# Moving the copy of the convolution results from VectorE to ScalarE

### What is the reference?

```python
q, k, v, u = mixer_inputs(h, g, w_in)            # u = a * sigmoid(b)
attn = swa_prompt(q, k, v, sinks)                # window 128, softmax with sinks
y = depthwise_conv(u_hist, w_dw)                 # 31 taps, 1024 channels
yf = (y + b_dw)                                  # <- the add that is moved
conv = silu(layer_norm(yf, ln_g, ln_b))
h = h + concat(attn, conv) @ w_out
h = h + relu(rms_norm(h) @ w_up)**2 @ w_down
...
```

### Which lines change?

All 24 copies of convolution results move from VectorE's program to ScalarE's, at the same places of the list; the last chunk's three copies come after ScalarE's copies of `uo`, and on VectorE they vanish from the first two steps of the output projection. The waits go with them. The order on TensorE is untouched.

```diff
+        def act_y(e, c, g):
+            bank, n = PB[(4, 5, 4)[g] if c == 7 else 3], 512 if g < 2 else 128
+            e.wait_ge(s_cm, 3 * c + g + 1)
...
+            e.activation(out=yT[:, c, g * 512:g * 512 + n], in_=bank[:, 0:n], func=AF.Identity,
+                         bias=convp[:, c, 0:1]).then_inc(s_y, 1)
...
             for what, c, tg in MID:
                 if what == "g":
                     act_gate(e, c, tg)
+                elif what == "c":
+                    act_y(e, c, tg)
                 elif what == "h1" and c < NU:
                     act_exp(e, c)
             for half_ in range(2):
...
+            for g in range(3):
+                act_y(e, 7, g)
             act_ln(e, 0, 0)
...
-        def dve_y(e, c, g):
...
-            e.tensor_scalar(yT[:, c, g * 512:g * 512 + n], bank[:, 0:n], convp[:, c, 0:1], None,
-                            op0=ALU.add).then_inc(s_y, 1)
...
-                elif what == "c":
-                    dve_y(e, c, tg)
...
-                if i == 0:
-                    dve_y(e, 7, 0)
-                elif i == 1:
-                    dve_y(e, 7, 1)
-                    dve_y(e, 7, 2)
```

More of the change, by code:

```diff
@@ L747, in act_exp @@
             e.activation(out=esk[a % 4][:], in_=dlt[a % 4][:], func=AF.Exp).then_inc(s_es, 1)
+        def act_y(e, c, g):
+            bank, n = PB[(4, 5, 4)[g] if c == 7 else 3], 512 if g < 2 else 128
+            e.wait_ge(s_cm, 3 * c + g + 1)
+            if c == 0 and g == 0:
+                e.wait_ge(d_convp, 16)
+                e.wait_ge(s_ra, ra_after[-1])
+                e.wait_ge(d_kvo, 34 * 16)
+                e.wait_ge(s_qt, nq)
+            elif c == 4 and g == 0:
+                e.wait_ge(s_sc, 4)
+                e.wait_ge(s_pv, 4)
+            e.activation(out=yT[:, c, g * 512:g * 512 + n], in_=bank[:, 0:n], func=AF.Identity,
+                         bias=convp[:, c, 0:1]).then_inc(s_y, 1)
         def act_ln(e, tg, q):
```

### What does the profiler show before the change?

One profiled execution on the slowest core, in us unless ns is written; L12 is line 12 of the kernel. 1 busy time (PEld: TensorE's weight loads), 2 busy tenths in 40 slices (PEclk: granted clock), 3 DMA queues, 4 the chain that ended last, 5 costly groups with the idle time before them and its releaser, 6 DMA issues.

```text
span 1549.6 us, 24689 instructions; the slowest of 8 cores (1541.3 to 1549.6 us)
## 1 busy us (share of the span) xinstructions
PE 1493.4 (96%) x9180; PEld 789.2 (51%) x9180; DVE 551.3 (36%) x1126; ACT 325.0 (21%) x749; POOL 62.0 (4%) x70
## 2 busy tenths in 40 slices
PE   5999999998999899999999999999999999999997
PEld 2544555554444466544456654446664445665443
DVE  3622677675474722212222222112222112222117
ACT  3632222221544521100011110001110001111222
POOL 1010000000000000000000000000000000000000
PEclk9999999999999999999999999999999999999999
DMA  9887375665845357846544454346534654465336
GB/s 227 184 136 76 67 104 84 118 107 124 279 86 80 41 65 100 117 80 133 81 69 55 66 85 68 55 60 83 77 55 59 85 74 56 56 86 77 55 55 244
DMA packets 113844, 147.50 MB, mean 95 GB/s; under 512 B 4289, under 2 KB 94145, under 8 KB 111841
## 3 DMA queue, kind: packets, MB, share of 16 engines
q0 software_dynamic: 94544, 93.95, 44.8%
q1 hardware_dynamic: 19186, 51.98, 11.7%
HBM read 215.61 MB, written 15.99 MB: 149 GB/s over the span
## 4 chain that ended last, share of the span: by engine, by line
PE 88%; DMA 5%; DVE 2%; issue 2%; SPq 1%; ACT 1%; DVEq 0%; POOL 0%; ACTq 0%; POOLq 0%
PE pb L608 32%; PE pb L591 30%; PE pb L574 7%; PE pb L385 6%; PE pb L412 4%; PE pb L424 4%; DMA W<-w_up 2%; DMA W<-w_in 1%; SPq L1256 1%; PE pb L450 1%; DMA MT<-UT 1%; PE sc L468 1%; PE pb L364 1%; PE sc L364 0%; DMA xs<-xin 0%
## 5 line engine op out<-in xcount | busy, mean ns | idle before, releaser
L591 PE MATMUL pb<-xT,W 128*128 128x384 bf16 x3072 | 500.3, 326 | 1.9 <-DMA W<-w_up 1.7
L608 PE MATMUL pb<-W,AT 128*128 128x512 bf16 x2304 | 497.9, 379 | 0.0
L591 PEld LDWEIGHTS pb<-xT,W 128*128 128x128 bf16 x3072 | 300.4, 98 | 200.9 <-issue 2.4
L608 PEld LDWEIGHTS pb<-W,AT 128*128 128x128 bf16 x2304 | 225.4, 98 | 271.4
L831 ACT ACTIVATE rtmp<-pb 128x384 f32<-128x384 f32 x192 | 94.3, 491 | 776.4 <-PE pb L591 776.4
L1173 DVE TENSOR_TENSOR AT<-rtmp 128x384 bf16<-128x384 f32 x192 | 107.2, 558 | 393.0 <-ACT rtmp L831 393.0
L1184 DVE TENSOR_TENSOR h<-h,pb 128x512 f32<-128x512 f32 x144 | 99.1, 688 | 377.4 <-PE pb L608 377.4
L385 PE MATMUL pb<-W,xT 128*128 128x512 bf16 x448 | 105.6, 390 | 5.8 <-DMA W<-w_in 5.8
L412 PE MATMUL pb<-xT,W 128*128 128x384 bf16 (+1 forms) x384 | 71.8, 342 | 0.9 <-ACT QT L716 0.9
L385 PEld LDWEIGHTS pb<-W,xT 128*128 128x128 bf16 x448 | 43.6, 100 | 56.1 <-issue 12.3
L674 ACT ACTIVATE sqscr<-h 128x512 bf16<-128x512 f32 x72 | 45.3, 630 | 115.8 <-DVE h L1184 84.7
(11 more groups left out here) (141 smaller groups left out, 778.9 us busy)
## 6 DMA issues: line engine op xcount, KB each, us to landing
W<-w_up POOLq DMA_DIRECT2D x16, 2048.0 KB, 21.2
W<-w_down POOLq DMA_DIRECT2D x16, 2048.0 KB, 17.2
MT<-UT SPq DMA_DIRECT2D x128, 104.0 KB, 2.6
xs<-xin SPq DMA_DIRECT2D x10, 1024.0 KB, 9.3
W<-w_in POOLq DMA_DIRECT2D x8, 1024.0 KB, 18.7
W<-w_out POOLq DMA_DIRECT2D x4, 2048.0 KB, 17.6
y<-h SPq DMA_DIRECT2D x8, 1024.0 KB, 4.5
h<-xin SPq DMA_DIRECT2D x3, 2304.0 KB, 16.9
```

What stands on the lines that cost most here:

```text
L591: ins = e.matmul(PB[n % 4][:, 0:384], W[tile % 2][:, kc, fc * 128:(fc + 1) * 128], xT2[:, kc, tg * 384:(tg + 1) * 384], start=(kc == 0), s ...
L608: ins = e.matmul(PB[6 + k][:], AT[:, c, (b - 1) * 128:b * 128], W[tile % 2][:, c, :], start=(c == 0), stop=(c == 15))
```

### How fast was the old version?

| quantity | value |
|---|---|
| profiled execution: its own time, and the span of its trace | 1551.13 us, 1549.6 us |
| TensorE (PE) busy in the span | 1493.4 us, 96% |
| VectorE (DVE) busy in the span | 551.3 us, 36% |
| ScalarE (ACT) busy in the span | 325.0 us, 21% |
| PE, DVE, ACT busy from 250 to 300 us (inside the middle stage) | 46.33, 36.87, 13.33 us of 50 |
| DVE copies into `yT`: 128x512, and 128x128 | 0.75 us, 0.34 us |
| convolution matmuls, chunks 0 to 6 (L450) | 672, 31.5 us busy |

### What was expected?

The prediction took TensorE to bound the kernel, in the middle stage too. Later copies of part 1 lose 5.5 us and freed VectorE returns 1.5 to 2, net about 3.7: 1553.2 us, range 1550.0 to 1557.0.

### Faster or slower?

Change in run time: +0.45%.

The changed kernel takes 1556.82 us (median of 4 runs, 1555.25 to 1557.85) against 1549.52 us: a ratio of 1.0045, with a 95% interval from 1.0033 to 1.0057, or 5 to 9 us slower. The runs told under the experiments are of another day, on which the kernel before took 1550.77 us; their times and ratios leave out executions in which the cores of one half of the chip ran at a lower clock.

The account below looks back on a forecast made before the run.

Parts of the forecast that it names:

- Only the copy of part 1 counts: Middle stage: part 2 of the convolution waits 7.2 us in 7 waits for part 1's copy; other copies hide behind work.
- The copy lies behind that unit's exponentials, part 2 starts about 0.9 us later: Part 1's copy on ScalarE starts 1.05 us later, takes 0.63 us; part 2 0.9 us later, about six times: 5.5 us lost.
- Freed VectorE gives back 1.5 to 2 us: VectorE, freed of 0.75 us, ends most of TensorE's 2.9 us of waits for the attention output: 1.5 to 2 us back.
- The net is about 3.7 us: Whole kernel: 5.5 us lost to later copies of part 1, less 1.5 to 2 us given back, about 3.7 us slower.
- The rival, that relief of VectorE brings the maxima forward and the time stays: Middle stage: all 2.9 us of waits go, maxima come earlier, copy hardly late; 1549.5 us stays. Within 0.2%: chance 0.37.

### Why was the prediction right in its direction and too small in its size?

**The main cause.** The copy of part 1, the second of a chunk's three convolution parts, stands behind the exponentials of the newest attention unit once it is on ScalarE, so TensorE waits 1.84 us for it in a round (from one chunk's part 2 to the next chunk's) instead of 0.91 us; and after 24 of the 40 such waits behind the first round, on the eight cores, TensorE's granted clock falls to 0.50, its lower level, for some microseconds, at 1.5 us each time. With this one copy put back on VectorE, and the other 17 copies left on ScalarE, the ratio to the kernel before was 1.0000 (0.999 to 1.001); with this copy alone on ScalarE it was 1.0036 (1.0021 to 1.0050); the whole change measured 1.0045. That these drops go with the longer waits was shown by filling the waits: with the copy as late and unused matmuls in the wait, the ratio was 1.0013.

**"Only the copy of part 1 counts": right.** The two runs just named show it from both sides. Part 0's and part 2's copies have a value group or the next gates of TensorE's work to hide behind.

**"The copy lies behind that unit's exponentials, part 2 starts about 0.9 us later": right.** The trace shows 0.93 us (0.91 to 1.84) in five rounds; in the first, where TensorE had waited 2.27 us before, the wait grew by only 0.4 us. Together the waits grew by 4.9 us, where 5.5 were forecast. The copy itself was expected at 0.63 us and took 0.70. That the place and not the engine is at fault was shown by letting ScalarE take this copy ahead of the exponentials: the same 0.69 us copy, still on ScalarE, and the ratio became 0.9969, a wait of 0.26 us. It fits what the Trainium skill says of ScalarE's and VectorE's queues ("TensorE: Matmul & The Clock Gate", section "Architectural detail: the array is 16× 32×32, not 1× 128×128"): they are strictly first in, first out. The trace agrees: the copy's input was complete at 259.02 us, ScalarE stood idle until the exponentials began at 259.59, and it began the copy at 260.70, after them.

**"Freed VectorE gives back 1.5 to 2 us": right in kind, too small.** TensorE's wait for the attention output went from 2.9 to 1.6 us; five waits of 0.26 us vanished and the one of 1.6 us stayed. Small gaps around such a wait, which the rows of waits do not list, vanished as well: a round without a drop of the clock grew by 0.41 us, 28.07 to 28.48, and not by 0.93. So 0.52 us came back in each, an estimate of some 3 us over the six rounds in which attention units are left.

**"The net is about 3.7 us": this sum left a term out.** It priced the longer waits by their length alone and took TensorE's matmuls as fixed. With the measured sizes its own terms make 4.9 less 3, about 2 us. That agrees with the run in which the same late copy was kept and 1.3 us of unused matmuls ran in each wait: it was 2.0 us slower than the kernel before (ratio 1.0013, 1.0001 to 1.0026), or some 3 us if the drop of the first round, which the filling took away too, is counted; the granted clock from 200 to 370 us was 1.00 on all eight cores. After the change it was 0.95 to 0.98 from 228 to 370 us, where it had been 1.00 on every core before. On the core with the longest span three of the five rounds that follow the first have a drop, at 1.5 us each: 4.5 us. On the eight cores it is two to four of five. In one of the three the kernel before lost 1.2 us to a wait for a DMA, and that wait is gone under the drop, so about 3.3 us of the 4.5 come on top of the 2.

These make some 5 us. Between the first and the last part 2 of the middle stage the traces show 4.4 us, and the two executions that were traced differ by 4.1 us (1551.13 and 1555.25). The medians differ by 7.3, with an interval from 5 to 9: the traced execution of the changed kernel was the fastest of its four, and that of the kernel before slower than each of the four timed beside the change. Where the other 3 us lie no trace shows.

The direction was thus right for the reason given, but the time lies in the stated range by luck: 1556.82 us against its upper end of 1557.0, two of the four runs above that end, and no term of the sum for what brought it there.

**The rival, that relief of VectorE brings the maxima forward and the time stays: wrong.** VectorE finished the scaled maximum 2.86 us after the scores began on TensorE before the change and 2.87 us after it: its work just in front, the gating, waits for TensorE (1.08 us idle ahead of it after the change), so relief has nothing to bring forward there.

The trace of before had the sign of the missing term, though not its size: the first round of the middle stage had the longest wait for the copy, 2.3 us, and there, before the change already, the gate group behind part 2 took over 4 us on every core, where it takes 2.76 us in the later rounds.

### What carries over to other kernels?

When work moves to an engine that is mostly idle, look at what stands ahead of it in that engine's own order and what releases that, not at its busy share: ScalarE was 21% busy and delivered 0.9 us late, and taking the urgent copy before the exponentials turned +0.45% into -0.31%. Price a longer wait of TensorE also by what the clock does after it: compare the length of the same matmul group in rounds with and without the wait, since here the drops that the change added cost at least as much as the waits.

### What did the runs show of the hardware that was not expected?

A wait of 1.84 us was followed by the lower clock in some rounds and not in others, on the same core and with the same instructions around it (gate groups of 3.91 and 2.76 us, one round apart); waits of 0.91 us in the same place were never followed by it. With 1.3 us of matmuls in each wait, which left 0.70 us of it idle, the clock stayed at 1.00 in all of these rounds. The length of a wait alone does not decide: a DMA wait of 1.82 us was followed by the lower clock in the run with part 1's copy back on VectorE, and one of 3.06 us was not in the run with the filled waits. What decides was not tried. The Trainium skill has a related case ("TensorE: Matmul & The Clock Gate", section "A second HAM failure mode: psum-queue depth-cycling"): a kernel cycling through PSUM banks whose short idle times between groups make the clock swing between its two levels. The trace shows such a swing, with a granted clock of 1.00 from 260 to 262 us and 0.50 from 264 to 266; but TensorE waits here for the copy of a single bank, and no run shows whether the cause is the same.
